# Own rows picked from token-major x by TensorE, fewer constants loaded, the freed buffer in the weight ring

### Which function is being tuned?

```python
def reference(x, mem, attn_norm, w_in, ...):
    xn = rms_norm(x, attn_norm)
    proj = xn @ w_in                            # gla q,k,v,r; gates; natten q,k,v; memory q
    y_gla, y_na, y_mem = gla_group(...), natten_group(...), memory_group(...)
    x = x + concat([y_gla, y_na, y_mem]) @ w_out
    h = rms_norm(x, ffn_norm)
    gate, up = split(h @ ffn_w13, 2)            # d_ff = 5632
    return x + (silu(gate) * up) @ ffn_w2
```

### Which lines change?

The own rows are no longer loaded. TensorE adds them into the output projection's PSUM bank with the 0/1 matrices `to_own`, from `quarters`, ahead of that bank's first matmuls. The memset of the unused partitions and the waits on both go. The host sends 480 of 1056 constant columns; GpSimd builds the others from the identity. The second half of the `quarters` buffer joins the ring at tile 66 instead of 58, and the first half at tile 67 (one more slot). Two waits for the constants become waits for GpSimd's work.

```diff
-LATE_SLOTS = (35, 38, 45, 49, 50, 51, 52, 53, 58)
+LATE_SLOTS = (35, 38, 45, 49, 50, 51, 52, 53, 66, 67)
-C_IDENT, C_FOLD, C_FOLD2, C_ONES, C_COLMASK = 0, 128, 192, 320, 448
-C_CUM, C_BETWEEN, C_TO_A, C_TO_OWN, C_COLS = 480, 736, 800, 928, 1056
+C_IDENT, C_COLMASK, C_CUM, C_BETWEEN, C_COLS = 0, 128, 160, 416, 480
+C_FOLD, C_FOLD2, C_ONES, C_TO_A, C_TO_OWN, C_ALL = 480, 544, 672, 800, 928, 1056
...
-            quarters[:, :, 1, :]]
+            quarters[:, :, 1, :], quarters[:, :, 0, :]]
...
-                    sp.wait_ge(*((g_ke, 2), (g_scored, 2), (a_pv, 2), *[(unit_done, SPLIT[-1] + 1)] * (UNIT_SLOTS + 2), (px, 8)
-                                 )[LATE_SLOTS.index(n)])
+                    sp.wait_ge(*((g_ke, 2), (g_scored, 2), (a_pv, 2), *[(unit_done, SPLIT[-1] + 1)] * (UNIT_SLOTS + 2),
+                                   *[(x_added, 4)] * 2)[LATE_SLOTS.index(n)])
...
-            sp.dma_start(const[:], consts).then_inc(const_landed, 16)
+            sp.dma_start(const[:, 0:C_COLS], consts).then_inc(const_landed, 16)
...
-                if n == 58:
-                    sp.wait_ge(px, 8)
-                    sp.dma_start(quarters[0:TQ, :, 0, :], x_own_in.rearrange("q (i c) -> q i c", c=CH)).then_inc(xres_landed, 16)
...  GpSimd, after the gains
+            pool.memset(ones, 1.0)
+            pool.memset(to_own.rearrange("p b m -> p (b m)"), 0.0).then_inc(consts_built, 1)
+            pool.wait_ge(const_landed, 16)
+            pool.wait_ge(consts_built, 1)
+            pool.tensor_tensor(fold, ident[:, 0:TQ], ident[:, TQ:P], ALU.add)
+            for i in range(2):
+                pool.tensor_tensor(fold2[:, i * TQ:(i + 1) * TQ], ident[:, 0:TQ], ident[:, TQ:P], ALU.add)
+            by_grid_row = ident.rearrange("p (r j) -> p r j", j=GW)
+            for a in range(2):
+                pool.tensor_copy(to_A[:, a, :].rearrange("p (r j) -> p r j", j=KC), by_grid_row[:, :, a * KC:(a + 1) * KC])
+            for b in range(NT):
+                last = pool.tensor_copy(to_own[:, b, b * 2 * OC:(b + 1) * 2 * OC].rearrange("p (r j) -> p r j", j=OC),
+                                        by_grid_row[:, :, 0:OC])
+            last.then_inc(consts_built, 1)
...  GpSimd, after norm_outputs(0, ...)
-            pool.wait_ge(px, 8)
-            pool.wait_ge(o_scaled, 1)
-            pool.memset(quarters[TQ:P, :, 0, :], 0.0).then_inc(xres_zeroed, 1)
-            pool.wait_ge(xres_zeroed, 1)
...  VectorE
-                        if c == 0:
-                            dve.wait_ge(xres_zeroed, 1)
-                            dve.wait_ge(xres_landed, 16)
-                        dve.tensor_tensor(x1[:, c, :], ps[:, c, :], quarters[:, c, 0, :], ALU.add
-                                          ).then_inc(x1_added, 1)
+                        dve.tensor_copy(x1[:, c, :], ps[:, c, :]).then_inc(x1_added, 1)
...  TensorE, output projection, at i == 0 and q == 0 of each chunk c
+                        for b in range(NT):
+                            mm = pe.matmul(ps[b * TQ:(b + 1) * TQ, c, :], to_own[:, b, :], quarters[:, c, b, :],
+                                           start=True, stop=False)
+                        mm.then_inc(x_added, 1)
                     k0 = OUT_GROUPS[i] + 2 * q
-                    folded(lambda k: yT_s[:, k0 + k, :], c, u, i == 0 and q == 0, i == 3 and q == 1)
+                    folded(lambda k: yT_s[:, k0 + k, :], c, u, False, i == 3 and q == 1)
...  TensorE, at units 11 and 26
-                    pe.wait_ge(const_landed, 16)
+                    pe.wait_ge(consts_built, 2)
...  TensorE, at unit 23
                     pe.wait_ge(k_scaled, 1)
+                    pe.wait_ge(const_landed, 16)
```

More of the change, by code:

```diff
@@ L139, with build_layer @@
 Y_AT = [(12, 1, 85), (0, 5, 98), (4, 5, 106), (8, 6, 111)]
-def build_layer(nc, wstream, memT, xT_in, x_in, x_own_in, vec, consts, maskb, gate_w, wg2s, bias_in, out):
+def build_layer(nc, wstream, memT, xT_in, x_in, vec, consts, maskb, gate_w, wg2s, bias_in, out):
     with ExitStack() as ctx:
@@ L198, in build_layer @@
         vcol = sb("vcol", [P, V_COLS])
-        const = sb("const", [P, C_COLS])
+        const = sb("const", [P, C_ALL])
         mask_b = sb("mask_b", [P, NT, TQ], I32)
@@ L279, in build_layer @@
         vec_landed, const_landed, mask_landed = sem("vec_landed"), sem("const_landed"), sem("mask_landed")
+        consts_built = sem("consts_built")
         gate_landed, wg2_landed, bias_landed = sem("gate_landed"), sem("wg2_landed"), sem("bias_landed")
-        xres_zeroed, xres_landed, out_stored = sem("xres_zeroed"), sem("xres_landed"), sem("out_stored")
+        x_added, out_stored = sem("x_added"), sem("out_stored")
         zeroed = sem("zeroed")
@@ L1267 @@
     consts[:, C_IDENT:C_IDENT + P] = p[:, None] == p[None]
-    consts[:, C_FOLD:C_FOLD + TQ] = p[:, None] % TQ == np.arange(TQ)[None]
-    consts[:, C_FOLD2:C_FOLD2 + P] = p[:, None] % TQ == p[None] % TQ
-    consts[:, C_ONES:C_ONES + 192] = 1.0
     tile_row, rho = p // TQ, np.arange(NROW)
@@ L1278 @@
             consts[:, lo:lo + 16] = (ends * valid).reshape(P, 16)
-        m = np.arange(TQ)
-        consts[:, C_TO_OWN + b * TQ:C_TO_OWN + (b + 1) * TQ] = (
-            p[:, None] == (m // OC % 2 * GW + m % OC)[None]) & (m // OC // 2 == b)[None]
-    for a in range(2):
-        m = np.arange(TQ)
-        consts[:, C_TO_A + a * TQ:C_TO_A + (a + 1) * TQ] = p[:, None] == (m // KC * GW + a * KC + m % KC)[None]
     halves = [stream(h) for h in range(COLSPLIT)]
@@ L1319 @@
         in_maps.append({
-            "wstream": wstream, "memT": memT, "xT_in": transposed(xr[A_rows]), "x_in": by_columns(xr), "x_own_in": np.ascontiguousarray(xr[own_rows]),
+            "wstream": wstream, "memT": memT, "xT_in": transposed(xr[A_rows]), "x_in": by_columns(xr),
             "vec": vec, "consts": per_core, "maskb": maskb, "gate_w": gate_w,
```

### What did one profiled run look like?

How to read it: one execution, slowest core, us unless ns; L and a number is a source line. 1 busy time by engine, 2 the same in 40 slices (tenths; PEclk the granted TensorE clock), 3 DMA queues, 4 the chain that set the end, 5 groups by cost and what they waited for, 6 DMA issues and landing times.

```text
span 584.3 us, 5788 instructions; the slowest of 8 cores (577.0 to 584.3 us)
## 1 busy us (share of the span) xinstructions
PE 487.8 (83%) x2344; PEld 226.7 (39%) x2344; DVE 108.6 (19%) x173; ACT 130.2 (22%) x220; POOL 33.1 (6%) x43
## 2 busy tenths in 40 slices
PE   8999999989999999997877677867667667677775
PEld 4788664665566643432322221312212222222222
DVE  3788622545520220200000000000000000000000
ACT  4778344632613410220000000000000000000000
POOL 1003200302210110000000000000000000000000
PEclk9999999999999999999799998889999999999899
DMA  7999999999999999999999999999999999999991
GB/s 229 340 328 342 346 330 333 343 334 333 345 338 342 321 290 364 346 347 344 345 320 336 340 345 344 343 315 347 343 341 343 320 346 335 347 341 335 332 333 54
DMA packets 31160, 191.36 MB, mean 327 GB/s; under 512 B 3293, under 2 KB 3421, under 8 KB 10014
## 3 DMA queue, kind: packets, MB, share of 16 engines
q1 hardware_dynamic: 31054, 190.86, 97.1%
q10 hardware_dynamic: 80, 0.13, 0.1%
HBM read 190.72 MB, written 0.26 MB: 327 GB/s over the span
## 4 chain that ended last, share of the span: by engine, by line
DMA 53%; PE 44%; DVE 1%; SPq 1%; ACT 1%; issue 0%; DVEq 0%; ACTq 0%
DMA raw<-wstream 25%; PE ps L916 16%; PE ps L909 14%; DMA A_late<-wstream 12%; DMA stage<-wstream 6%; DMA k_e<-wstream 6%; DMA keys_gla<-wstream 5%; PE ps L973 3%; PE ps L1142 3%; PE ps L923 2%; PE ps L929 1%; PE ps L1065 1%; PE ps L1041 1%; PE ps L1077 1%; DVE w_lo L710 1%; PE ps L1068 0%
## 5 line engine op out<-in xcount | busy, mean ns | idle before, releaser
L916 PE MATMUL ps<-raw,x1T_s 128*64 128x512 f32 x352 | 91.5, 633 | 35.5 <-DMA raw<-wstream 35.5
L721 DVE TENSOR_TENSOR hT_s<-ps,silu_g 128x256 f32<-128x256 f32 x11 | 4.7, 425 | 316.2 <-PE ps L923 316.2
L710 DVE TENSOR_TENSOR w_lo<-raw,w_hi 128x1024 fp32r<-128x1024 f32 x38 | 51.3, 1352 | 37.8 <-ACT w_hi L484 37.6
L916 PEld LDWEIGHTS ps<-raw,x1T_s 128*64 128x64 f32 x352 | 21.9, 141 | 93.0 <-DMA raw<-wstream 68.3
L909 PE MATMUL ps<-w_hi,A_hi 128*128 128x512 f32 x128 | 52.8, 412 | 2.8 <-DVE w_lo L710 2.2
L909 PE MATMUL ps<-w_lo,A_hi 128*128 128x512 f32 x128 | 50.0, 391 | 0.0
L909 PE MATMUL ps<-w_hi,A_lo 128*128 128x512 f32 x128 | 50.0, 390 | 0.0
L484 ACT ACTIVATE w_hi<-raw 128x1024 fp32r<-128x1024 f32 x38 | 39.9, 1060 | 25.9 <-DMA raw<-wstream 15.2
L916 PE MATMUL ps<-raw,own_x 128*64 128x512 f32 x152 | 37.2, 605 | 0.0
L916 PE MATMUL ps<-w_late,x1T_s 128*64 128x512 f32 x120 | 29.9, 623 | 8.3 <-DMA w_late<-wstream 8.2
L687 ACT ACTIVATE gate_f<-ps,stat 128x512 f32<-128x512 f32 x11 | 7.6, 687 | 121.4 <-PE ps L916 121.4
(11 more groups left out here) (197 smaller groups left out, 492.3 us busy)
## 6 DMA issues: line engine op xcount, KB each, us to landing
raw<-wstream SPq DMA_DIRECT2D x106, 1024.0 KB, 25.8
w_late<-wstream SPq DMA_DIRECT2D x21, 1024.0 KB, 32.9
A_late<-wstream SPq DMA_DIRECT2D x14, 1024.0 KB, 33.3
keys_gla<-wstream SPq DMA_DIRECT2D x8, 1024.0 KB, 27.7
k_e<-wstream SPq DMA_DIRECT2D x8, 1024.0 KB, 33.5
memory<-wstream SPq DMA_DIRECT2D x8, 1024.0 KB, 24.8
stage<-wstream SPq DMA_DIRECT2D x7, 1024.0 KB, 34.4
stage<-x_in SPq DMA_DIRECT2D x4, 512.0 KB, 26.3
```

What stands on the lines that cost most here:

```text
L710: dve.tensor_tensor(w_lo[:, i % UNIT_SLOTS], raw[slot[u // 2]][:, 2 * (u % 2):2 * (u % 2) + 2], w_hi[:, i % UNIT_SLOTS].bitcast(F32), ALU. ...
L916: mm = pe.matmul(ps[k * TQ:(k + 1) * TQ, bank, :], stationary(k), raw[slot[u // 2]][:, 2 * (u % 2) + k, :], start=first, stop=last)
```

### How fast was the old version?

| | |
|---|---|
| time, median of 3 (lowest, highest) | 583.44 us (582.48, 586.27) |
| the profiled execution, its time / span of its slowest core | 586.15 / 584.3 us |
| spans of the eight cores | 577.0 to 584.3 us |
| TensorE, VectorE, ScalarE, GpSimd busy | 83%, 19%, 22%, 6% |
| HBM read, mean rate | 190.72 MB, 327 GB/s |
| chain that ended last, by engine | DMA 53%, TensorE 44% |

### Faster or slower?

The edit hardly moved the run time (-0.46%).

| | before | after |
|---|---|---|
| time, median of 20 runs (lowest of them) | 583.36 us (582.48) | 580.50 us (578.95) |
| ratio after to before | | 0.9954, 95% interval 0.9944 to 0.9965 |
| profiled execution, time / span of its slowest core | 586.15 / 584.3 us | 581.88 / 579.5 us |
| spans of the eight cores in it | 577.0 to 584.3 us | 575.5 to 579.5 us |

The change makes the kernel 0.46% faster: 2.7 us by the ratio, with an interval of 2.0 to 3.3 us.

A forecast was written before the change was run, and what follows sets the result against it. The prediction took the weight stream, at 336 to 340 GB/s, to bound the kernel. From 583.4 us it took 2.4 us for bytes and 0.3 us for the load's form, added work costing nothing: 580.7 us, range 577.3 to 584.3 us.

The forecast's parts named there:

- The own rows' 512 KB are worth 1.5 us by their bytes, and 0.3 us for their form: Stream: dropping the own rows' load saves its bytes at 340 GB/s, plus 0.3 us for 2 KB pieces on half the partitions.
- the dip to 303 and 278 GB/s on one core: Stream, 200 to 220 us, beside the rows' load: if partly its work, up to 1 us more returns; 0.3 us counted.
- The constants' 0.295 MB are worth 0.9 us: Stream: loading 480 of 1056 constant columns takes bytes off the path, part of the 2.4 us saving.
- the 2.4 us for both: Stream: rows' load and dropped constants, together 800 KB (0.819 MB) at 340 GB/s, save 2.4 us, all on the path.
- None of the added work empties the queue: Sync queue: added TensorE and GpSimd work and the changed ring leave transfers queued, so they cost nothing.
- the second late slot: Ring: one slot shorter than before until tile 66, one longer after it; neither empties the queue, no time counted.
- Eight matmuls take 1.9 us: TensorE, output projection: eight added matmuls of 64 rows by 512 take about 1.9 us, off the path.
- The row read as twelve matmuls: Profile before: twelve such matmuls took 2.79 us, the basis for about 1.9 us for the eight added.
- GpSimd's building takes 3 us and delays nothing: GpSimd, before TensorE's first use of the ones: about nine small operations, an estimated 3 us, against a filled ring.
- The rival, that the transfer engines run dry between 150 and 240 us: Added work, one slot less until tile 66, holds slots back: 4.9 us lost against 2.4 won, 586 us; no separate chance.

### Why was the prediction right in its time and wrong in two of its terms?

The time was forecast at 580.7 us, within 1% of before, and measured at 580.5 us. The main cause is the one named: the kernel is bound by its transfers, at 336 to 347 GB/s and a DMA share of 1.00 in most stretches, and the change takes transfers away. Most of the gain is the load of the core's own rows, which lands on 64 of the 128 partitions and costs about twice its bytes. With only that load left out of the kernel before, the ratio was 0.9949 (3.0 us), as much as the whole change brought (0.9954, 2.7 us).

**"The own rows' 512 KB are worth 1.5 us by their bytes, and 0.3 us for their form": right mechanism, under-sized.** The load is worth about 3.1 us. Left out of the kernel before it gave 3.0 us by the ratio and 3.2 ± 0.4 us by the mean of the eight cores' spans (± is one standard error); eight such loads added to the changed kernel (with one late slot) cost 27.0 us by the slowest core, 3.4 us each, and 2.9 us each by the mean core span. The cause is that it lands on 64 of the 128 partitions: the same eight loads with the same bytes and pieces spread over 128 partitions cost 15.0 us, 1.9 us each, and 1.8 by the mean core span. The prediction had the mark of it in hand, the dip to 303 and 278 GB/s on one core, and allowed up to 1 us; taken over all cores the dip (277 GB/s in the mean from 210 to 220 us) lacks about 2.0 us of stream, and 1.5 + 2.0 comes near the measured price. With the load left out the dip is gone (338 GB/s in the mean from 210 to 220 us).

The Trainium skill bears on this in "SBUF — State Buffer", section "Door 1: The DMA port swizzle": partitions 0 to 63 reach only 8 of the 16 ports through which transfers enter, with some 218 GB/s as their limit. By that figure, an estimate, 0.524 MB take 2.4 us in place of 1.5. The runs agree in direction (2.9 against 1.8 us a load by the mean core span) but the price is higher than this estimate; the loads' own rate was not isolated.

**"The constants' 0.295 MB are worth 0.9 us" (within the 2.4 us for both).** Neither shown nor refuted: with all constants loaded the changed kernel was 0.7 ± 0.7 us longer by the mean core spans.

**"None of the added work empties the queue", so it costs nothing: not quite, and the cause stays open.** Summed, 3.1 and 0.9 us are 4.0 us, and 2.7 were measured, so about 1.3 us went back. There are two candidates. The first is a dip that the changed kernel has of its own, 319 and 327 GB/s in the mean of the eight cores from 220 to 240 us, which lacks 1.1 us of stream and is not there in the kernel before without the load (340 and 344). It grew deeper with TensorE's picking done four times over (306 against 327 GB/s on core 4), stayed with the freed slots joining two tiles later, which took away the 8 us in which the sync queue issued nothing, and stayed with one late slot and with all constants loaded. That speaks for TensorE's picking as its source. But the deeper dip made no span longer that can be seen (mean core span of the dies at full clock 576.6 ± 0.3 against 576.8 ± 0.3 us).

The second is the second late slot, the first half of the freed buffer as one more place in the ring, which the prediction put at nothing. With one late slot in place of two the kernel was 4.2 ± 0.3 us shorter than before by the mean core span, as much as the two terms together, although the dip was still there (328 and 330 GB/s). In the same group of runs, two slots and all constants loaded took 2.7 ± 0.5 us more than one slot, of which the constants' bytes explain 0.9. That speaks for a cost of the second slot, some 1.8 us. Its tiles come in 2 KB pieces; whether that is the reason was not tested by itself.

**"Eight matmuls take 1.9 us": mis-sized.** They take 4.2 us. The row read as twelve matmuls held six, as a float32 matmul leaves two records. It mattered little, since the work is off the path: with 24 more of them the mean core span of the dies at full clock was 576.6 ± 0.3 us, against 576.8 ± 0.3 in the changed kernel, and TensorE, idle for 4 of the 20 us from 280 to 300 us in the changed kernel, was busy throughout (core 4 of both).

**"GpSimd's building takes 3 us and delays nothing": right in effect.** It takes 5.2 us, from 34.1 to 39.2 us, and TensorE uses its result at 45.7 us, with no idle time before it; from 60 to 120 us TensorE is busy for 59.88 us, before and after.

So the total was near by luck, by two errors that cancel: about 1.3 us too little for the load, and nothing for the 1.3 us or so that the rest of the change gives back. The rival, that the transfer engines run dry between 150 and 240 us and the kernel ends at 586 us, named the stretch in which the stream did thin; but the engines did not run dry (a share of 0.99 to 1.00), and nothing like its 4.9 us was lost.

### What carries over to other kernels?

In a kernel bound by its stream, price a side load by what it does to the rate around it, not by its bytes alone: look at the windows of all cores from its issue to its landing. If a load must stay, spread it over all 128 partitions; here that cut its price from 2.9 to 1.8 us by the mean core span (3.4 to 1.9 by the slowest core) for the same 512 KB. Do not count a dip in the rate as lost time by itself: here it matched where the load was taken out, and a deeper one later on made no span longer. Vary each added piece alone, the ones priced at nothing too. And find out how many records one matmul leaves before counting matmuls from records.

### What did the runs show of the hardware?

- A transfer to half the partitions holds up the stream around it: all transfers together moved 218 GB/s in a ten-us window in which such a load was on its way, then 387 GB/s. The DMA share does not show it (1.03 and 1.01); the GB/s column does.
- The price is not the same on every core. With the eight loads added, seven cores spanned 594.9 to 605.5 us and one 583.0 us in the profiled execution, so that the time of the slowest core gives a higher price (3.4 us a load) than the mean of the cores (2.9 us).
- A float32 matmul of 64 x 512 shows as two records; four records (two matmuls) took 1.03 to 1.08 us.
